# A mixture of experts on TensorE: two experts side by side in four column strips of 32 tokens, the rest through the overflow loop

### What is the reference?

```python
def grouped_moe(h, router_w, router_b, w_gate, w_up, w_down):
    t = h.reshape(-1, D)                    # 256 x 1024
    probs = softmax(t @ router_w)
    # of 4 groups of 4 experts the best group, of it the best TOP_K = 2 experts
    ...
    gates = jnp.sum(one_hot(expert_idx, N_EXPERTS) * w[..., None], axis=1)
    out = jnp.zeros_like(t)
    for e in range(N_EXPERTS):              # 16 experts, 1024 -> 512 -> 1024, f32
        a = jax.nn.silu(t @ w_gate[e]) * (t @ w_up[e])
        out = out + gates[:, e:e + 1] * (a @ w_down[e])
    return out.reshape(B, S, D)
# x = layer_norm(ALPHA * x + (1 + gate) * y), y the output of the sub-layer
```

### What does the change do?

- CAP is 32 instead of 64. The gate and up products of both experts of a pair run side by side in four column strips of 32, in one bank (4); so do the down products of both (bank 5).
- The pair is turned, gated and added back as one; `y` has 512 columns, with the two halves of the width on different partitions, and `add_back` has two products of 64 rows for each half of the tokens and each half of the width.
- The windows of a pair have two buffers and are copied a pair ahead.
- Tokens beyond the 32nd go through the overflow loop, whose rounds are still 32 tokens. In it the placement matrix is turned ahead of the activations, and one operation scales all 128 rows.
- `overflow` of both experts comes directly behind the pair's gate and up products.

The diff, without renamed semaphores and small matters:

```diff
@@ -25,7 +25,7 @@
 
 P = 128
 RING = 7
-CAP = 64
+CAP = 32
 BIG = 1e30
 FAR = 1e33
 
...
@@ -222,11 +222,12 @@
 
         taken[0] = 0
         xsT = part(P, KC, NSLOT + CAP)
-        gu = part(P, 2, FE)
-        sg = part(P, 2, 4, CAP)
-        aT = part(P, 2, 4 * CAP)
-        y = part(P, D)
-        put = part(P, NB, 2 * CAP)
+        picks = part(P, 2, FE)
+        gu = picks[:, 0, :]
+        sg = part(P, 4, 2, CAP)
+        aT = part(P, 4, 2, CAP)
+        y = part(P, FE)
+        put = part(P, NB, 2, 2, CAP)
         putT = part(P, S)
         opos = part(P, NB)
         oput = fold[:, 1, S:S + NB * P].rearrange("p (b s) -> p b s", b=NB)
...
@@ -246,7 +247,8 @@
         bf = colb[0:FROWS, COLS_BF:COLS_BF + 1]
 
         hflat = hT[:, :, :].rearrange("p k s -> p (k s)")
-        xw = hflat.rearrange("p (j k s) -> p j k s", j=2, k=KC)
+        xw = hflat.rearrange("p (w j k s) -> p w j k s", w=2, j=2, k=KC)
+        gate_rows = gbc[:, 1, 0:512]
         oxw = mrow[:, 0, :].rearrange("p (k s) -> p k s", k=KC)
         ogu = mrow[:, 1, :]
 
...
@@ -631,26 +634,28 @@
                     return [pool.value_load(tabw[0:1, k, bass.ds(e, 1)], min_val=(0, S, 0)[k], max_val=(S, NSLOT, CAP)[k])
                             for k in range(3)]
 
-                def window(j, o, ks=slice(0, KC)):
+                def window(i, j, o, ks=slice(0, KC)):
                     first, second, count = o
-                    link(g.tensor_copy(xw[:, j, ks, 0:CAP], xsT[:, ks, bass.ds(first, CAP)]))
-                    g.tensor_copy(xw[:, j, ks, bass.ds(count, CAP)], xsT[:, ks, bass.ds(second, CAP)]).then_inc(xw_r[j], 1)
+                    dst = xw[:, i % 2, j, :, :]
+                    link(g.tensor_copy(dst[:, ks, 0:CAP], xsT[:, ks, bass.ds(first, CAP)]))
+                    g.tensor_copy(dst[:, ks, bass.ds(count, CAP)], xsT[:, ks, bass.ds(second, CAP)]).then_inc(xw_r, 1)
 
                 pool.wait_ge(tab_w, l + 1)
                 starts = [begin(0, j) for j in range(2)]
                 for half in range(2):
                     for s_ in xs_ev:
                         pool.wait_ge(s_, 4 * l + 2 * half + 2)
-                    window(0, starts[0], slice(4 * half, 4 * half + 4))
-                window(1, starts[1])
-                pool.wait_ge(tab, l + 1)
-                for j in range(2):
-                    overflow(0, j)
-                for i in range(1, PAIRS):
-                    starts = [begin(i, j) for j in range(2)]
                     for j in range(2):
-                        spent(pool, N_MOE[l] + 6 * (i - 1) + 2 * j + 1)
-                        window(j, starts[j])
+                        window(0, j, starts[j], slice(4 * half, 4 * half + 4))
+                for i in range(PAIRS):
+                    if i + 1 < PAIRS:
+                        starts = [begin(i + 1, j) for j in range(2)]
+                        if i:
+                            pool.wait_ge(gu_mm, PAIRS * l + i)
+                        for j in range(2):
+                            window(i + 1, j, starts[j])
+                    if i == 0:
+                        pool.wait_ge(tab, l + 1)
                     for j in range(2):
                         overflow(i, j)
 
...
@@ -804,21 +809,15 @@
                     act.wait_ge(ga_mm, KC * l + k + 1)
                     modulated(xsT[:, k, 0:NSLOT], ps[:, gather_bank(k), :], (1, 4)[l], k).then_inc(xs_ev[0], 1)
                 act.wait_ge(tab, l + 1)
+                gt = ps[:, 4, :].rearrange("p (c j w s) -> p c j w s", c=4, j=2, w=2)
                 for i in range(PAIRS):
-                    n0 = N_MOE[l] + 6 * i
-                    q = i + 8 * l
+                    q = i + PAIRS * l
+                    act.wait_ge(gu_mm, q + 1)
+                    a.activation(gu, ps[:, 4, :], ACT.Copy).then_inc(gu_ev, 1)
                     overflow(i, 0)
-                    spent(act, n0 + 1)
-                    a.activation(gu[:, 0, :], ps[:, 4, :], ACT.Copy).then_inc(gu_ev[0], 1)
-                    act.wait_ge(tg_mm[0], q + 1)
-                    gt = ps[:, 4, :].rearrange("p (c s) -> p c s", c=4)
-                    a.activation(sg[:, 0, :, :], gt[:, :, 0:CAP], ACT.Sigmoid).then_inc(sg_r[0], 1)
                     overflow(i, 1)
-                    spent(act, n0 + 3)
-                    a.activation(gu[:, 1, :], ps[:, 5, :], ACT.Copy).then_inc(gu_ev[1], 1)
-                    act.wait_ge(tg_mm[1], q + 1)
-                    gt = ps[:, 5, :].rearrange("p (c s) -> p c s", c=4)
-                    a.activation(sg[:, 1, :, :], gt[:, :, 0:CAP], ACT.Sigmoid).then_inc(sg_r[1], 1)
+                    act.wait_ge(tg_mm, q + 1)
+                    a.activation(sg[:, :, :, :], gt[:, :, :, 0, :], ACT.Sigmoid).then_inc(sg_r, 1)
 
 
             for (u, kind, dst) in proj_units(0):
...
@@ -932,9 +928,18 @@
 
                 dve.wait_ge(gate_mm, norm + 1)
                 dve.wait_ge(gb_in[norm % 2], 16 * (norm // 2 + 1))
-                d.scalar_tensor_tensor(out=gbc[:, norm % 2, :],
-                                       in0=ps[:, bank:bank + 2, :].rearrange("p a b -> p (a b)"), scalar=1.0,
-                                       in1=gbc[:, norm % 2, :], op0=ALU.add, op1=ALU.add).then_inc(gr_r, 1)
+                if norm % 2:
+                    rows = (slice(0, 64), slice(64, P))
+                    for q in range(2):
+                        ins = d.scalar_tensor_tensor(out=gate_rows[rows[q], :], in0=ps[rows[q], bank + q, :], scalar=1.0,
+                                                     in1=gbc[rows[q], 1, 512 * q:512 * q + 512], op0=ALU.add, op1=ALU.add)
+                        if q == 0:
+                            link(ins)
+                        else:
+                            ins.then_inc(gr_r, 1)
+                else:
+                    d.scalar_tensor_tensor(out=gbc[:, 0, :], in0=ps[:, bank:bank + 2, :].rearrange("p a b -> p (a b)"),
+                                           scalar=1.0, in1=gbc[:, 0, :], op0=ALU.add, op1=ALU.add).then_inc(gr_r, 1)
                 dve.wait_ge(gr_r, norm + 1)
 
             def fold_cols(m):
...
@@ -1235,27 +1239,20 @@
             def experts(l):
                 def put_pair(i):
 
+                    own = lane[:, :].unsqueeze(1).broadcast_to([P, 2, CAP])
                     for b in range(NB):
                         for j in range(2):
-                            d.tensor_scalar(put[:, b, j * CAP:(j + 1) * CAP], lane[:, :],
+                            d.tensor_scalar(put[:, b, :, j, :], own,
                                             pos[:, b, bass.ds(i * 2 + j, 1)], gate[:, b, bass.ds(i * 2 + j, 1)],
                                             ALU.is_equal, ALU.mult).then_inc(putted, 1)
 
-                def glu(j, q):
-
-                    gt = ps[:, 4 + j, :].rearrange("p (c s) -> p c s", c=4)
-                    dve.wait_ge(sg_r[j], q + 1)
-                    d.tensor_tensor(sg[:, j, :, :], sg[:, j, :, :], gt[:, :, 0:CAP], ALU.mult).then_inc(tg_r[j], 1)
-                    dve.wait_ge(tg_r[j], q + 1)
-                    d.tensor_tensor(aT[:, j, :].rearrange("p (c s) -> p c s", c=4), sg[:, j, :, :],
-                                    gt[:, :, CAP:2 * CAP], ALU.mult).then_inc(at_r[j], 1)
-
-                def gated(out, lo, bank, done):
-
-                    for q, part_ in enumerate((slice(0, CAP), slice(CAP, P))):
-                        half = slice(512 * q, 512 * q + 512)
-                        d.tensor_tensor(out[lo:lo + CAP, half], ps[part_, bank, :], gbc[part_, 1, half],
-                                        ALU.mult).then_inc(done, 1)
+                def glu(q):
+
+                    gt = ps[:, 4, :].rearrange("p (c j w s) -> p c j w s", c=4, j=2, w=2)
+                    dve.wait_ge(sg_r, q + 1)
+                    d.tensor_tensor(sg[:, :, :, :], sg[:, :, :, :], gt[:, :, :, 0, :], ALU.mult).then_inc(tg_r, 1)
+                    dve.wait_ge(tg_r, q + 1)
+                    d.tensor_tensor(aT[:, :, :, :], sg[:, :, :, :], gt[:, :, :, 1, :], ALU.mult).then_inc(at_r, 1)
 
                 def overflow(i, j):
                     e = i * 2 + j
...
@@ -1266,14 +1263,14 @@
                     b0 = dve.value_load(tabb[0:1, bass.ds(e, 1)], min_val=0, max_val=2 * NE * ROUNDS)
                     with dve.If(n > 0):
                         with dve.Fori(b0, b0 + n) as g:
-                            k = g * 8
+                            k = g * 7
                             d.tensor_scalar(opos[:, :], opos[:, :], -float(OCAP), None, ALU.add).then_inc(o_dve, 1)
                             dve.wait_ge(o_dve, k + 1)
                             for b in range(NB):
                                 d.tensor_scalar(oput[:, b, :].rearrange("p (s e) -> p s e", s=4),
                                                 lane[:, 0:OCAP].unsqueeze(1).broadcast_to([P, 4, OCAP]), opos[:, b:b + 1],
```

(183 more changed lines are left out.)

### Where does the old version spend its time?

How to read it: one execution, slowest core, us unless ns; L and a number is a source line. 1 busy time by engine, 2 the same in 40 slices (tenths; PEclk the granted TensorE clock), 3 DMA queues, 4 the chain that set the end, 5 groups by cost and what they waited for, 6 DMA issues and landing times.

```text
span 865.9 us, 10845 instructions
## 1 busy us (share of the span) xinstructions
PE 824.0 (95%) x3752; PEld 387.7 (45%) x3752; DVE 365.0 (42%) x913; ACT 131.8 (15%) x355; POOL 81.8 (9%) x146
## 2 busy tenths in 40 slices
PE   6899999999999999899989999999999999989984
PEld 3584676445333333233338557754433333333331
DVE  2185867446312222122159587827522122212225
ACT  1002144011200000000020114612200000010010
POOL 1000000021110101001023000213101110010000
PEclk9999999999999999999999999999999999999998
DMA  9999994295999999999999799505599999999811
GB/s 355 429 419 429 430 394 188 109 406 202 371 427 426 424 430 424 427 427 425 425 426 423 322 419 422 210 1 220 189 426 430 425 427 424 427 427 427 361 51 48
DMA packets 23409, 304.59 MB, mean 352 GB/s; under 512 B 2720, under 2 KB 3232, under 8 KB 5280
## 3 DMA queue, kind: packets, MB, share of 16 engines
q1 hardware_dynamic: 22752, 303.14, 83.8%
q10 hardware_dynamic: 576, 0.40, 0.1%
HBM read 302.49 MB, written 1.05 MB: 351 GB/s over the span
## 4 chain that ended last, share of the span: by engine, by line
PE 89%; DVE 5%; DMA 3%; issue 1%; ACT 1%; POOL 0%; SPq 0%; DVEq 0%; ACTq 0%
PE ps L1743 25%; PE ps L1751 13%; PE ps L1756 7%; PE ps L1545 7%; PE ps L1574 7%; PE ps L1558 6%; PE ps L1658 6%; DMA ring<-in_ada_w_dram 3%; PE ps L1449 2%; PE ps L1726 2%; PE ps L1765 1%; PE ps L1836 1%; PE ps L1607 1%; PE ps L1775 1%; PE ps L1846 1%
## 5 line engine op out<-in xcount | busy, mean ns | idle before, releaser
L1744 PE MATMUL ps<-ring,hT 128*64 128x512 f32 x416 | 184.9, 595 | 0.0
L1743 PE MATMUL ps<-ring,hT 128*64 128x512 f32 x416 | 183.6, 594 | 0.0
L1743 PEld LDWEIGHTS ps<-ring,hT 128*64 128x64 f32 x416 | 55.9, 137 | 114.4 <-issue 114.4
L1248 DVE TENSOR_TENSOR arena<-arena,ps 128x256 f32<-128x256 f32 x32 | 13.5, 421 | 205.7 <-ACT arena L821 107.0
L415 DVE SCALAR_TENSOR_TENSOR spare<-ring,csig,spare 128x512 f32<-128x512 f32 x112 | 86.1, 769 | 3.8
L1751 PE MATMUL ps<-ring,arena 128*64 128x512 f32 x192 | 87.5, 598 | 0.0
L1752 PE MATMUL ps<-ring,arena 128*64 128x512 f32 x192 | 87.5, 598 | 0.0
L1756 PE MATMUL ps<-arena 128*128 128x512 f32 x144 | 66.5, 605 | 3.2 <-DVE arena L1257 3.2
L1545 PE MATMUL ps<-hT,ring 128*128 128x256 f32 x256 | 58.9, 394 | 1.5 <-ACT hT L690 1.5
L1257 DVE TENSOR_TENSOR arena<-ps,gbc 64x512 f32<-64x512 f32 x64 | 43.9, 686 | 29.2 <-PE ps L1752 28.2
L1558 PE MATMUL ps<-ring,hT 128*128 128x512 f32 x128 | 55.9, 595 | 0.0
(11 more groups left out here) (283 smaller groups left out, 1027.5 us busy)
## 6 DMA issues: line engine op xcount, KB each, us to landing
ring<-in_moe_w_gate_dram SPq DMA_DIRECT2D x26, 2048.0 KB, 18.8
ring<-in_moe_w_up_dram SPq DMA_DIRECT2D x26, 2048.0 KB, 16.9
ring<-in_ada_w_dram SPq DMA_DIRECT2D x24, 2048.0 KB, 14.8
ring<-in_moe_w_down_dram SPq DMA_DIRECT2D x24, 2048.0 KB, 18.1
ring<-in_fox_w_in_dram SPq DMA_DIRECT2D x6, 2048.0 KB, 20.8
spare<-in_moe_w_up_dram SPq DMA_DIRECT2D x6, 2048.0 KB, 19.1
stream<-in_moe_w_gate_dram SPq DMA_DIRECT2D x6, 2048.0 KB, 20.1
ring<-in_kv_ada_w_dram SPq DMA_DIRECT2D x4, 2048.0 KB, 15.6
```

What stands on the lines that cost most here:

```text
L1743: t.matmul(ps[0:CAP, bank, :], lhs(k), wcols(ng)[:, k, :], start=(k == 0), stop=(k == KC - 1))
L1744: mm = t.matmul(ps[CAP:P, bank, :], lhs(k), wcols(nu)[:, k, :], start=(k == 0), stop=(k == KC - 1))
```

### What were the times without the change?

| | |
|---|---|
| time, median of 3 runs | 866.4 us (866.02 to 870.02) |
| span of the profiled execution | 865.9 us |
| PE (TensorE matmul) busy | 824.0 us, 95% |
| DVE (VectorE) busy | 365.0 us, 42% |
| ACT (ScalarE) busy | 131.8 us, 15% |
| POOL (GpSimd) busy | 81.8 us, 9% |
| chain that ended last | PE 89%, DVE 5%, DMA 3%, issue 1%, ACT 1% |
| DMA | 304.59 MB, mean 352 GB/s |

### Did it help?

New time over old: 1.083, so slower.

The changed kernel takes 938.9 us (936.3 to 943.96, 4 runs) against 866.2 us: 1.083 times as long (95% interval 1.079 to 1.087), 72.7 us more.

What follows compares the result with a forecast made beforehand. TensorE was taken to set the end, with DMA close below. Pairs save 177 us, overflow rounds add about 151: some 26 us ahead, of which 23 were taken off the 866.2 us. Predicted 843 us, range 822 to 880.

Steps and rivals of the forecast that it cites:

- The number and the price of the rounds: Overflow loop: 17 rounds instead of three, perhaps 11 us each instead of 12.17, about 151 us more in all.
- mostly waits between engines: Overflow loop of the kernel before: a round's 12.17 us were said to be mostly TensorE and other engines waiting for each other.
- 177 us saved on 16 pairs: Both expert stages: side-by-side products and the cheaper add-back were to save TensorE 11 us a pair, 177 us in all.
- 15 us of TensorE instead of 26: One expert pair: 7.2 + 3.6 + 2.0 + 1.1 us of work, 13.9 us, plus 1 us of new waits, against 26.07 us.
- 3 us left for waits for weights: Expert stages: of some 26 us gained on TensorE, 23 us were taken off the time, the rest left to DMA waits.
- 463 before less 23: Both expert stages: their time in the kernel before, less the 23 us that the prediction took off the whole time.
- a light pair that outruns the weights and rounds that cluster: Expert stages: two cases in which part of TensorE's gain of some 26 us is lost again in waits for DMA.
- 26 us less was forecast: TensorE's path: 177 us saved on pairs against about 151 us more for rounds, putting it ahead by some 26 us.
- The way to the other side: Overflow loop: 20 or more rounds at 12 us cost 204 us more against 177 saved, near 893 us; slower had chance 0.24.

### Why was the prediction wrong?

**The measured outcome and its main cause.** The kernel became 8.3% slower (938.9 against 866.2 us). The main cause is the 14 further overflow rounds that a limit of 32 tokens brings. With only that limit moved, in the old order and the old strips, the kernel took 1041.0 us (one run), 174 us more. All the rest of the change wins 102 us of that back, and that is too little. Without any overflow round the changed kernel took 844.0 us: that is the time that was forecast with 17 of them.

**The number and the price of the rounds held.** The overflow loop takes the tokens that do not fit an expert's slots, 32 a round. The prediction estimated 17 rounds from a mean load of 32 and three heavy experts, at 11 us each in the new order and 12.2 in the old. The trace after has 17 (136 records of the loop's add-back, 8 a round); a round takes 11.0 to 11.2 us in the changed kernel, and 12.5 us each was the price of 14 of them in the old order. That the count came out to the round is luck in part, since nothing in the trace before shows how many experts have more than 32 tokens. And a round before was not "mostly waits between engines": of its 12.17 us its four groups of products took 8.7 (3.62, 1.10, 1.97 and 1.99), and TensorE's waits for the other engines took 3.4 (4.6, 3.1 and 2.4 us over three rounds).

**The step that failed: 177 us saved on 16 pairs.** The prediction gave every pair of experts 15 us of TensorE instead of 26 and set this in full against the rounds, with 3 us left for waits for weights. Two things are wrong with it, and they account for the 96 us between 843 and 939.

- *Waits for weights: 66 us where 3 were allowed.* A pair without rounds needs 15 to 21 us of TensorE, but its six pieces take 29.5 us at 427 GB/s. The weights were nearly the limit before: without any rounds the old form took 850.5 us and the new one 844.0, and in the new one TensorE waited 120 us for `up` pieces, with the pairs of the first layer 29.4 to 30.3 us apart. Its two expert stages took 226 and 214 us, 440 in all: as much as the forecast left for them with the rounds (463 before less 23). In the heavy pairs nothing of this is made up, since a ring of 9 buffers, four of them held until the pair's last round is done, can't load ahead: DMA moved 157 GB/s during three rounds in a row, and the fourth piece of the next pair was issued only behind them. The prediction named both ways of losing time, a light pair that outruns the weights and rounds that cluster, but it gave them 3 us and never set its own 15 us a pair beside the 29.5 us of DMA. A light pair waits for its bytes and a heavy one holds DMA up, and the two add. Handing the four buffers back ahead of the rounds in the second layer gave 13 us; halving the bytes there took all its 24.8 us of waits away and gave 28 us.
- *A pair costs TensorE 17.6 us, not 15.* The two stages of the changed kernel (250 and 286 us) less 66 us of waits and 17 rounds of 11.1 us leave 282 us for 16 pairs. The same sum before, 228 and 235 us less three rounds of 12.2, leaves 426 us, 26.6 a pair. So a pair saved 9.0 us and not 11: 144 us and not 177, while the rounds cost 189 less 36.5, or 152 us and not 151. TensorE's own path is 8 us longer, where 26 us less was forecast, a miss of 34 us; 8 and 66 are the 74 us between the profiled executions.

**Where the 2.6 us come from.** The 15 us were 14 us of work and 1 us of waits. The work was sized well: at the full clock the side-by-side product took 7.07 us (7.2 forecast) and the down products 3.64 us (3.6). What came on top is mostly lost clock and idle time. In the third to eighth pairs of both layers, 12 in all, the side-by-side product took 102.7 us by the chain, 17.9 us above 12 times 7.07. In each of them TensorE had waited for a piece. Behind the four waits of 0.9 to 2.5 us the product took 7.07 us; behind the eight of 3.4 to 15.4 us it took 8.50 to 10.08 us. In the window from 318 to 330 us, behind a wait of 4.55 us, the granted clock was 0.72, so part of it ran at 1.2 GHz, and the product took 10.08 us. This agrees with the Trainium skill, "TensorE: Matmul & The Clock Gate", section "HAM oscillation — how this bites in real kernels": a TensorE that pauses for DMA pays a second time when it resumes. In the kernel before the clock was 0.99 and 1.00 in the same stages. A further 12.8 us are idle times ahead of the placement matrix's transposes, and 10.2 us are waits for the activations that the second expert of a pair used to cover. That is 41 us, less the 16 that the forecast had for waits: 25 of the 42 us by which 16 pairs exceeded it. The other 17 us are not itemised in full; 5.2 of them are one wait for a round's window at the start of the second layer. Waits for DMA are not all that lowers the clock, either: with half of the weight bytes in the second layer TensorE waited for no piece there, and the clock of the stage was 0.93, against 0.91 with them.

**The way to the other side that the prediction named** was 20 or more rounds at 12 us each, for 893 us. It had the right sign and rounds as the cause, but not what made them win: no more than the expected 17 ran, and they outweighed pairs that saved far less than 177 us.

**What stays open.** Waits, clock and rounds act on each other, so the parts above are accounts of the trace and not all of them separate experiments: no run changed the clock alone. Nor was a ring with more buffers tried. The side-by-side product starts only when four pieces have landed, where the old order started with two, and no run separated that from the other waits. The kernels without rounds in the new form, with 17 rounds in the old one, and with halved bytes were timed once each; their differences are large against the scatter of the kernel before (864.2 to 870.0 us), save for the 6.5 us between the two forms without rounds, which may be some us off.

### What carries over to other kernels?

Before counting a saving on the busy engine, look at the next limit in the same window: TensorE at 26 us a pair beside 29.5 us of bytes had next to nothing to give (6.5 us for a form that takes a third off a pair's work), while every round put on top of it in that form was paid in full (12.5 us each). With uneven work behind a shallow ring don't compare means: take for each piece the longer of compute and load, and count what the ring can still load while a long one runs. Four buffers taken at once and held through a loop whose count depends on the data are four that can't be loaded ahead: to hand them back ahead of the loop was worth 13 us in one layer.

### What did the runs show of the hardware?

- **Idle time behind a branch.** Where a pair has no round, TensorE idles between the side-by-side product and the transposes of the placement matrix behind it, with nothing in the trace to wait for. The profile calls this "issue". In the changed kernel without rounds that was 16 times, 33.0 us in all, and very uneven: 4.9 us over the eight pairs of the first layer, 28.1 us over the eight of the second. Two of the second layer's, in the chain:

```profile
672.46 4.98 issue
...
702.70 4.71 issue
```

  The code of both layers is the same apart from its place in the program. The Trainium skill, "Runtime: NRT & Kernel Launch", section "Instruction fetch mechanics", says that a taken branch whose target is not in the fetched pages forces a fetch before execution can go on; skipping the loop's body may be such a branch, and the uneven size would fit, but no run here was made to show it. In the changed kernel with its rounds five pairs had none, with 12.8 us of such idle time. Without rounds each gap of 4.6 us and more was followed by a wait of 5.95 to 7.6 us for a piece, so much of them cost nothing; with halved weights two of them, 4.9 and 3.6 us, stood in the chain.
- **The clock after a pause.** f32 products of 128x512 in four strips took 592 ns in the middle of a stage and up to 1062 ns behind a wait. Two of the waits in the changed kernel, the idle time in brackets; the first was followed by a product at full speed, the second by a slower one:

```profile
289.28 7.07 PE L1735 MATMUL ps<-ring,hT 128*32 128x512 f32 x64 [2.49 <-DMA ring<-in_moe_w_up_dram]
351.24 8.77 PE L1735 MATMUL ps<-ring,hT 128*32 128x512 f32 x64 [3.40 <-DMA ring<-in_moe_w_up_dram]
```

- **Slow products without a long pause.** With halved weights in the second layer no product there waited for DMA. Still the down products of a round, 1.97 us at full speed, took 3.1 to 3.7 us in four of the ten rounds of that layer, behind an idle time of 1.01 us, where the six others had 1.01 to 1.13 us; one of the four:

```profile
796.70 3.35 PE L1774 MATMUL ps<-stream,fold 128*32 128x512 f32 x16 [1.01 <-DVE fold L1280]
```

  What lowers the clock inside a round was not isolated.
